# First three experts cast straight into their slots, first rows gathered by index, no rows of zeros

**Profiler page.** How to read it: one execution, slowest core, us unless ns; L and a number is a source line. 1 busy time by engine, 2 the same in 40 slices (tenths; PEclk the granted TensorE clock), 3 DMA queues, 4 the chain that set the end, 5 groups by cost and what they waited for, 6 DMA issues and landing times.

```text
span 1625.4 us, 34914 instructions; the slowest of 8 cores (1594.5 to 1625.4 us)
## 1 busy us (share of the span) xinstructions
PE 1170.9 (72%) x11562; PEld 901.2 (55%) x11562; DVE 890.8 (55%) x2115; ACT 776.1 (48%) x1244; POOL 657.9 (40%) x833
## 2 busy tenths in 40 slices
PE   2899899961777677685368888888627887778553
PEld 2788687741666565564245555554416665566342
DVE  2567677763333333232458898888543433333378
ACT  2455455440444344333447877777413444444353
POOL 3011433335244344333255455444343544444562
PEclk9999999985799799797599998899858999999765
DMA  9999899995999799795999975556857999999595
GB/s 164 223 170 182 140 153 130 163 179 158 297 318 333 215 318 311 234 324 185 282 146 157 152 147 133 114 105 118 142 205 241 289 320 327 324 333 340 191 336 181
DMA packets 125075, 356.91 MB, mean 220 GB/s; under 512 B 40865, under 2 KB 51521, under 8 KB 117812
## 3 DMA queue, kind: packets, MB, share of 16 engines
q0 software_dynamic: 53648, 131.25, 44.1%
q1 hardware_dynamic: 71252, 223.44, 41.3%
HBM read 566.11 MB, written 161.48 MB: 448 GB/s over the span
## 4 chain that ended last, share of the span: by engine, by line
PE 32%; DMA 30%; DVE 17%; issue 11%; ACT 5%; POOL 4%; DVEq 1%; SPq 1%; ACTq 0%; POOLq 0%
DMA sb_stg<-wcat 10%; PE psb L1133 8%; PE psb L761 7%; DMA ys<-sb_yr 4%; DMA sb_arena<-wcat,sb_o_rw 4%; DMA sb_wov<-wcat,sb_o_rw 4%; DMA sb_y<-ys,sb_slot 3%; PE psb L773 3%; PE psb L1502 2%; PE psb L1156 2%; DVE sb_rp L1680 2%; DMA sb_arena<-w_in 2%; PE psb L1096 2%; PE psb L416 2%; PE psb L1553 2%
## 5 line engine op out<-in xcount | busy, mean ns | idle before, releaser
L761 PE MATMUL psb<-sb_xnA,sb_arena 128*128 128x256 bf16 (+1 forms) x1728 | 196.6, 274 | 22.2 <-DMA sb_arena<-w_in 13.1
L1012 DVE CAST sb_arena<-sb_stg 128x1024 bf16<-128x1024 f32 x93 | 65.4, 703 | 234.7 <-DMA sb_stg<-wcat 234.3
L761 PEld LDWEIGHTS psb<-sb_xnA,sb_arena 128*128 128x128 bf16 x1728 | 164.4, 101 | 45.7 <-issue 26.4
L1133 PE MATMUL psb<-sb_xT,sb_arena 128*128 128x160 bf16 x2048 | 163.5, 240 | 15.9 <-DVE sb_hd L1250 9.8
L1133 PEld LDWEIGHTS psb<-sb_xT,sb_arena 128*128 128x128 bf16 x2048 | 149.8, 101 | 31.5 <-issue 30.6
L1250 DVE TENSOR_TENSOR sb_hd<-psb,sb_sil 128x256 bf16<-128x256 f32 (+1 forms) x128 | 58.2, 455 | 159.9 <-PE psb L1133 138.2
L1133 PE MATMUL psb<-sb_xU,sb_arena 128*128 128x128 bf16 x1056 | 75.9, 238 | 67.3 <-DMA sb_arena<-wcat,sb_o_rw 65.4
L1188 ACT ACTIVATE sb_xT<-psb 128x1024 bf16<-128x1024 bf16 x64 | 65.5, 1024 | 119.5 <-PE psb L1096 119.5
L156 POOL DMA_INDIRECT sb_xo<-xs,sb_o_rx x64 | 68.4, 1069 | 132.4 <-PE psb L1096 119.4
L1133 PEld LDWEIGHTS psb<-sb_xU,sb_arena 128*128 128x128 bf16 x1056 | 70.9, 108 | 79.6 <-issue 77.0
L1014 ACT ACTIVATE sb_arena<-sb_stg 128x1024 bf16<-128x1024 f32 x93 | 97.7, 1050 | 29.1 <-DMA sb_stg<-wcat 28.9
(11 more groups left out here) (229 smaller groups left out, 2712.2 us busy)
## 6 DMA issues: line engine op xcount, KB each, us to landing
sb_stg<-wcat SPq DMA_DIRECT2D x186, 512.0 KB
wb<-wcat POOLq DMA_DIRECT2D x99, 512.0 KB, 16.1
sb_arena<-wb SPq DMA_DIRECT2D x33, 1024.0 KB, 12.5
ys<-sb_yr SPq DMA_DIRECT2D x64, 512.0 KB
sb_arena<-wb SPq DMA_DIRECT2D x33, 512.0 KB, 12.7
sb_xg<-xs SPq DMA_DIRECT2D x64, 256.0 KB, 14.2
sb_h<-xT POOLq DMA_DIRECT2D x8, 1024.0 KB, 31.3
xs<-sb_zrow SPq DMA_DIRECT2D x1, 8192.0 KB, 113.6
```

The source lines that it names most:

```text
L761: mm = nc.tensor.matmul(ph(bank, half, n), lhsT=wcol(j, c, part), rhs=xn[ti % 2][:, c, :n], start=(c == 0), stop=(c == NCH - 1))
L1012: nc.vector.tensor_copy(out=out, in_=in_).then_inc(S("castd"), 1)
L1133: mm = nc.tensor.matmul(ps[:, bank * 512 + f * n:bank * 512 + (f + 1) * n], lhsT=w_[:, col:col + 128], rhs=x_[:, c, 0:n], start=(c == 0), ...
```

**Starting point.**

- time, median of 3 runs: 1640.65 us (1622.18 to 1662.21)
- the profiled execution: 1627.75 us, span 1625.4 us (core 4, the slowest)
- busy: PE, DVE, ACT, POOL: 72%, 55%, 48%, 40% of the span
- MoE 0, 409 to 760 us: PE busy 259.5 us of 351, DMA share 0.89
- stream, 830 to 1170 us: PE busy 279.5 us of 340, DMA share 0.75
- MoE 1, 1223.5 to 1530 us: PE busy 242.4 us of 306.5, DMA share 0.90
- write of zeros to `xs`: 1 transfer, 8192 KB, 113.6 us from issue to landing

**Reference program.**

```python
h = h + short_conv_mixer(rms_norm(h, conv_norm_g[0]), conv_w_in[0], conv_w[0], conv_w_out[0])
h = h + hierarchical_moe(rms_norm(h, ffn_norm_g[0]), ...)
k_band, v_band = shared_kv(h, kv_norm_g, w_kv, pos)
h = h + sliding_window_attention(rms_norm(h, attn_norm_g[0]), w_q[0], w_o[0], sinks[0], k_band, v_band, pos)
h = h + hierarchical_moe(rms_norm(h, ffn_norm_g[1]), ...)
h = rms_norm(h, final_norm_g)

def hierarchical_moe(xn, ...):
    ...
    # top-1 of 4 groups, then top-2 of the 8 experts in it; combine is (T, 32) with 2 nonzeros per row
    for e in range(N_EXPERTS):
        hdn = jax.nn.silu(t @ w_gate[e]) * (t @ w_up[e])
        out = out + (hdn * combine[:, e:e + 1]) @ w_down[e]
```

**Patch.** The zeros are no longer written. `load_x`, the first rows of an m unit, moves from a plain transfer issued by SP to an indirect gather issued by GpSimd; its index table `r_main` sends empty rows out of bounds, where they are skipped, and three VectorE memsets clear the three row buffers once per layer. Experts 0 to 2 of each layer are no longer copied: GpSimd loads them from the float32 weights with a cast on the way, near the end of the stage before. In layer 1 experts 8, 16 and 24 are copied in their place, and so no longer cast from `stg`. For the last tile of a layer the slot arithmetic is done by VectorE, in paired instructions, in place of ten on GpSimd. The gather of overflow unit 0's weights moves from ahead of the barrier to behind the first row gathers. In the stream stage `wo` and `wk`/`wv` change places in `arena`.

```diff
-COPIED = [[0, 1, 2] + [e for e in range(5, NE, 2) if e not in (13, 23)], [0, 1, 2] + list(range(3, NE, 2))]
+COPIED = [[e for e in range(5, NE, 2) if e not in (13, 23)], [e for e in range(3, NE) if e % 2 or e in (8, 16, 24)]]
...
                 pool.wait_ge(S("table"), 2 * table + 1)
-                gather(arena[:, 3, :], o_rw[table][:, 0:1], wcat_d[table][:], NE * 128 - 1).then_inc(S("wo0"), 16)
             for name, n in waits:
...
+        def slots_dve(l, d, B):
...
+            V(nc.vector.tensor_tensor(out=T("tt"), in0=T("pos"), in1=row(c_turn, 32), op=ALU.mult))
+            V(nc.vector.scalar_tensor_tensor(out=T("val"), in0=T("pos"), scalar=128.0, in1=row(c_rest, 32), op0=ALU.is_ge, op1=ALU.mult))
+            done()
+            V(nc.vector.tensor_tensor(out=T("tt"), in0=T("tt"), in1=row(c_delta, 32), op=ALU.add))
+            V(nc.vector.tensor_tensor(out=T("val"), in0=T("val"), in1=T("pos"), op=ALU.add))
+            done()
+            V(nc.vector.scalar_tensor_tensor(out=T("tt"), in0=T("pos"), scalar=float(CAP), in1=T("tt"), op0=ALU.is_ge, op1=ALU.mult))
+            V(nc.vector.tensor_tensor(out=T("val"), in0=T("val"), in1=row(c_base, 32), op=ALU.add))
+            done()
+            V(nc.vector.tensor_tensor(out=T("val"), in0=T("val"), in1=T("tt"), op=ALU.add))
+            done()
+            nc.vector.tensor_tensor(out=B["pick"][:, 0:nb, :, :], in0=B["sel"][:, 0:nb, :, :],
+                                    in1=T("val").unsqueeze(2).to_broadcast([128, nb, 2, 32]), op=ALU.mult).then_inc(S("pick"), 1)
...
             elif i == g["slots"]:
+                if last_tile(l, d):
+                    slots_dve(l, d, B)
                 dve.wait_ge(S("gex"), D_ + 1)
...
-            if i == STAGE[l]["slots"]:
+            if i == STAGE[l]["slots"] and not last_tile(l, d):
...
-                if l == 0 and bb == 0:
-                    pool.wait_ge(S("zero"), 16)
...
+            V(nc.vector.tensor_scalar(out=O["em"], in0=cnt[l][:], scalar1=c_p, scalar2=float(1 << 20), op0=ALU.is_le, op1=ALU.mult))
...
+            V(nc.vector.scalar_tensor_tensor(out=r_main[:], in0=O["em"], scalar=c_p, in1=c_base, op0=ALU.add, op1=ALU.add))
...
+        def load_first(l, e):
+            nc.gpsimd.dma_start(out=arena[:, gm(l, e) % 3, :], in_=wcat_d[l][e * 128:(e + 1) * 128, :]).then_inc(S("w%d" % e), 16)
...
-                    nc.sync.dma_start(out=xs[0:4096, :].rearrange("(a p) d -> p a d", p=128),
-                                      in_=zrow[:].bitcast(U16).unsqueeze(1).to_broadcast([128, 32, D])).then_inc(S("zero"), 16)
-                    for e in range(3):
-                        sp.wait_ge(S("jval"), NS - 8 + 2 * e + 2)
-                        load_copied(0, e, 0)
-                        load_copied(0, e, 1)
...
+                        for e in range(3):
+                            if k == NS - 8 + 2 * e + 3:
+                                pool.wait_ge(S("jval"), k - 1)
+                                load_first(0, e)
...
                 def load_x(e):
                     g = gm(l, e)
-                    sp.wait_ge(S("turn"), turn_id[("m", l, e - 3)] + 1 if e >= 3 else 0)
-                    nc.sync.dma_start(out=xg[g % 3][:].bitcast(U16), in_=xs[e * 128:(e + 1) * 128, :]).then_inc(S("xg%d" % (g % 3)), 16)
+                    pool.wait_ge(S("turn"), turn_id[("m", l, e - 3)] + 1 if e >= 3 else 0)
+                    gather(xg[g % 3][:].bitcast(U16), r_main[:, e:e + 1], xs[:], NSLOT - 1).then_inc(S("xg%d" % (g % 3)), 16)
...
                 def moe_pool():
                     for name, n in rows_landed(l):
                         pool.wait_ge(S(name), n)
-                    pool.wait_ge(S("clearx"), 2 * l + 2)
-                    for t in range(2):
-                        load_xh(t)
+                    pool.wait_ge(S("clearx"), 5 * l + 1)
+                    load_xh(0)
+                    pool.wait_ge(S("clearx"), 5 * l + 3)
+                    for e in range(2):
+                        load_x(e)
+                    pool.wait_ge(S("clearx"), 5 * l + 4)
+                    load_x(2)
+                    gather(arena[:, 3, :], o_rw[l][:, 0:1], wcat_d[l][:], NE * 128 - 1).then_inc(S("wo0"), 16)
+                    pool.wait_ge(S("clearx"), 5 * l + 5)
+                    load_xh(1)
                     for i in range(NX):
...
+                            if kk < K and seq[kk][0] == "m" and seq[kk][1] + 3 < NE:
+                                load_x(seq[kk][1] + 3)
...
                 def moe_dve():
-                    for b in xh:
+                    for b in [xh[0]] + [xg[gm(l, e) % 3] for e in range(3)] + [xh[1]]:
                         nc.vector.memset(b[:].bitcast(F32), 0.0).then_inc(S("clearx"), 1)
...
+                        if k == 8 * (NT - 1) + 16:
+                            pool.wait_ge(S("proj"), last_rope(NT - 1) + 1)
+                            pool.wait_ge(S("vproj"), NT)
+                            load_first(1, first_in(0))
+                            load_first(1, first_in(1))
+                        if k == 8 * (NT - 1) + 34:
+                            pool.wait_ge(S("oproj"), 4 * (NT - 1))
+                            load_first(1, first_in(2))
```

More of the change, by code:

```diff
@@ L82, in wait_ge @@
             self.eng.wait_ge(sem, n)
-SOFT = {"x", "xh", "yh", "win", "wout", "zero", "sc", "sd", "cp", "w", "xo", "wo", "yo", "wk", "wv", "ya", "yb", "cs", "tab", "wq", "woa", "fy", "wx"}
-COPIED = [[0, 1, 2] + [e for e in range(5, NE, 2) if e not in (13, 23)], [0, 1, 2] + list(range(3, NE, 2))]
+SOFT = {"x", "xg", "xh", "yh", "win", "wout", "zero", "sc", "sd", "cp", "w", "xo", "wo", "yo", "wk", "wv", "ya", "yb", "cs", "tab", "wq", "woa", "fy", "wx"}
+COPIED = [[e for e in range(5, NE, 2) if e not in (13, 23)], [e for e in range(3, NE) if e % 2 or e in (8, 16, 24)]]
 PIECE = 128 * 6144 // 3
@@ L191, in build_program @@
         o_rw = [sb(es, "o_rw", [128, NOV[0]], I32)] * 2
+        r_main = sb(es, "r_main", [128, 32], I32)
         r_tail = sb(es, "r_tail", [128, 8], I32)
@@ L447, in rows_pe, with last_tile, V, done @@
             mm.then_inc(S("rowsT"), 1)
+        def last_tile(l, d):
+            return d == len(TILES[l]) - 1
+        def slots_dve(l, d, B):
+            nb, D_ = TILES[l][d][1] // 128, tile_id(l, d)
+            T = lambda k: B[k][:, 0:nb, :]
+            row = lambda ap, w: ap.unsqueeze(1).to_broadcast([128, nb, w])
+            def V(ins):
+                nrv[0] += 1
+                ins.then_inc(S("rv"), 1)
+            def done():
+                dve.wait_ge(S("rv"), nrv[0])
+            V(nc.vector.tensor_tensor(out=T("tt"), in0=T("pos"), in1=row(c_turn, 32), op=ALU.mult))
[11 more added lines that the diff above has]
+                                    in1=T("val").unsqueeze(2).to_broadcast([128, nb, 2, 32]), op=ALU.mult).then_inc(S("pick"), 1)
         def dispatch_dve(l, d, i, B, gi):
@@ L567, in overflow_room @@
             for k, n in (("onesf", 128), ("cum", 32), ("le", 32), ("lc", 32), ("ce", 32), ("ej", 1), ("cp", 1), ("bj", 1), ("cn", 1), ("hi", 1),
-                         ("b128", 1), ("t1", 1), ("t2", 1), ("et", 32), ("four", 4), ("diag", 4 * NOV[l]), ("iv", NOV[l]), ("at", NOV[l]), ("aw", NOV[l])):
+                         ("b128", 1), ("t1", 1), ("t2", 1), ("em", 32), ("et", 32), ("four", 4), ("diag", 4 * NOV[l]), ("iv", NOV[l]), ("at", NOV[l]), ("aw", NOV[l])):
                 O[k] = f[:, at:at + n]
@@ L692, in phase_conv @@
                 cw = sb(st, "cw", [128, 8, 3], F32)
-                zrow = sb(st, "zrow", [128, D], BF16)
                 rstd = sb(st, "rstdA", [128, TW], F32)
@@ L717, in conv_sp @@
                         nc.sync.dma_start(out=es32[i], in_=sinkrow_d[i:i + 1, :]).then_inc(S("tab2"), 16)
-                    sp.wait_ge(S("zrow"), 1)
-                    sp.wait_ge(S("win7"), 16)
-                    nc.sync.dma_start(out=xs[0:4096, :].rearrange("(a p) d -> p a d", p=128),
-                                      in_=zrow[:].bitcast(U16).unsqueeze(1).to_broadcast([128, 32, D])).then_inc(S("zero"), 16)
-                    for e in range(3):
-                        sp.wait_ge(S("jval"), NS - 8 + 2 * e + 2)
-                        load_copied(0, e, 0)
-                        load_copied(0, e, 1)
                 def conv_pool():
@@ L880, in conv_dve @@
                     dve.wait_ge(S("cw"), 16)
-                    nc.vector.memset(zrow[:], 0.0).then_inc(S("zrow"), 1)
                     nc.vector.memset(u[:, :, 0:2], 0.0).then_inc(S("u_zero"), 1)
@@ L972, in wait_weights @@
                 def wait_weights(kind, i, part):
-                    if kind == "m" and i in COPIED[l]:
+                    if kind == "m" and i < 3:
+                        pe.wait_ge(S("w%d" % i), 16 * (l + 1))
+                    elif kind == "m" and i in COPIED[l]:
                         name, n = weights_at(l, i, part)
@@ L1016, in moe_sp @@
                 def moe_sp():
[L1017 to L1022, removed]
```

(14 more changed lines are left out.)

**Outcome.** Run time went up by 3.0%.

The changed kernel takes 1676.8 us (median of 4 runs, 1674.03 to 1693.47) against 1635.95 us for the kernel before on the same chip: ratio 1.0301, 95% interval 1.0249 to 1.0353. It is slower by 3.0%, where 1.2% faster than the 1640.65 us of the table had been forecast.

The account below looks back on a forecast made before the run. Transfers were taken to set the time where the change acts. Last-tile slots 5, rows first 9, later overflow weights -6 and fewer MoE 1 bytes 9 summed to 17 us saved; forecast 1621 us, range 1598 to 1646.

Parts of the forecast that it names:

- The 64 new gathers run with three units of lead: I take nothing.: First-row gathers in the expert stages: about 1.3 us of GpSimd each, issued three units ahead, counted as no gain or loss.
- The way to the other side: Expert stages: GpSimd waits for transposes ahead of stores and weight gathers; 0.4 us lost per unit gives 9 us lost, 1650 us.
- Transfers as what sets the time: Where the change acts, transfers set the time; inside an expert stage DMA engines are busy 90% at 296 GB/s.
- Three experts fewer to cast, 9 us in MoE 1: MoE 1 moves 4.5 MB less; 15 us if transfers alone set the pace, taken as 9 us saved.
- The start, 9 us saved and 6 given back: Start of both expert stages: rows requested first save 7 us in layer 0 and 2 in layer 1; later overflow weights cost 6.
- The giving back: Start of both expert stages: overflow weights for units 0 and 1, asked for later, cost 3 us of waiting in each layer.

**Why the prediction was wrong.**

**The main cause.** The kernel became slower because the gathers of first rows, about 1.3 us of GpSimd each, were put into GpSimd's in-order stream just ahead of the tail stores and the gathers of overflow weights. Two buffers hold these weights, and the next 3 MB can only be asked for once the matmuls of an overflow unit have freed one. GpSimd used to be mostly ready for that moment and asked 0.8 to 1.3 us after it (median by core, MoE 0). Now it waited for the transposes that free the row buffer, which end just before those matmuls, and then had the gather and the held-up tail store to issue first, 1.3 us each: it asked 2.5 us after. The delay lies in a loop (free the buffer, ask, transfer, matmul, free) that sets the pace of much of both expert stages. With the first rows alone put back on plain transfers the kernel took 1636.01 us, ratio 1.0002 to before, in place of 1.0301. With only this route put into the kernel before, the ratio was 1.0267. With the same wait for the transposes and idle fills in place of the gathers, no transfer added, it was 1.0234. No run has the gather without the wait, so how the 2.5 us divide between them is read from the trace and not measured by a change.

**"The 64 new gathers run with three units of lead: I take nothing."** This is the step that failed. The lead protects who needs the rows; it does not protect what stands behind the gather on its engine. Measured, the gathers cost 11.0 us in MoE 0 and 27.1 in MoE 1, 0.6 us for each of the 64. With the same gathers issued behind the weight gathers, 29 to 30 of these 38 us came back. GpSimd was busy 134 of 306.5 us in MoE 1, and that share hid that its idle time was the wait that kept the loop short.

**The way to the other side had the mechanism and the wrong size.** The prediction named just this, GpSimd waiting for each transpose ahead of its stores and weight gathers, with 0.4 us lost for each of 64 units and 1650 us. The trace of before held what was needed to see how much hangs on it: GpSimd's weight gathers begin with idle time released by TensorE, and the next overflow matmul waits for just that transfer. The loss was 0.6 us a unit, which in the same sum makes 21 us lost and not 9. The rest is the savings that did not come: with the first rows on plain transfers, so without this loss, the kernel should have been 17 us faster than before and was not faster at all (ratio 1.0002). Its first expert matmul came 3.2 us earlier and MoE 1 was 10.7 us shorter, but MoE 0 was 6.6 us longer and the stream stage 7.2. (The terms of the forecast add up to 1624 us; its last line says 1621, with no term for the difference.)

**Transfers as what sets the time.** The DMA share of 0.90 was read as a limit that would stay. For the kernel before there is support: on its slowest core the float32 pieces lead the chain of waits with 10% of the span. After the change they are gone from the chain, the share in MoE 1 on the slowest core is 0.80 and the stage 16.4 us longer in the median of the cores. What had kept the transfers nearly full was that they were asked for early enough; some 1.5 us later each time, they were not. Behind a long wait the clock was lower too: in the run with idle fills, after a wait of 5.12 us for such weights the granted clock was 0.50 (1.2 GHz) and 32 matmuls took 3.57 us; at 1.00 (2.4 GHz), with no wait ahead, they took 1.95.

**Three experts fewer to cast, 9 us in MoE 1: right in size.** With the first rows on plain transfers MoE 1 was 10.7 us shorter than before. In the kernel with the gathers issued later, putting back the copies and loads as before made MoE 1 9.9 us longer (on the four cores of one die). Whether the bytes or the casts saved it, no run tells. The forecast did not count the other side of this part. The three direct cast loads of 3 MB go into GpSimd's transfer queue among the scatters of the router's last tiles, and ScalarE then waited for these scatters (19.5 us on one core, 4.3 with the loads taken out). The stream stage was 12 us longer with these loads than without, and the part gave about nothing.

**The start, 9 us saved and 6 given back.** The barrier came 1.9 us earlier in layer 0, where 2.5 were forecast. From there to the first expert matmul it was 14.5 us (median of the cores) where it had been 16.9. A matmul 11 us behind the barrier and 7 us saved were forecast, from the core where that stretch was longest but one, 18.8 us. In layer 1, where 2 us were forecast, it was 13.0 in both kernels. The giving back was real in layer 0, but it was not the weights: the overflow rows stood behind 3 MB of weights in the queue, and TensorE waited for them 3.48 to 7.41 us on five of eight cores. The wait stayed on five cores with the first rows on plain transfers (4.00 to 6.90 us) and was on none where only their route was changed, so it belongs to the later gather of these weights. The Trainium skill, in "Perfetto Trace Analysis", section "DMA Instruction — SWDGE (GPSIMD)", says that the end shown for such an instruction is that of making its descriptors, not of moving the data. The trace agrees: an overflow-row gather shown as 1.00 us from 408.37 held its reader until 423.19.

**What stays open.** The kernel with the gathers issued later has expert stages near those of the one without them (336.5 and 298.3 us against 336.4 and 289.5), yet its ratio is 1.0174 and not 1.00. The remaining 6 to 9 us in MoE 1 may be GpSimd's time at its new place or the transfers. Its slowest core is 36 us above the median of the cores, where it is 15 in the kernel before. The excess is on the four cores of one die, and 37 us of TensorE's idle time on each of them in MoE 1 has no wait that the profile shows, against under 0.5 us on the other die. The changed kernel has the same on one die (25 us) and not on the other (0.2), and there too MoE 1 grew from 298 to 316 us, so the main cause stands without it. What this idle time is stays open, and so do the 6.6 us in MoE 0 beyond the wait for overflow rows.

**What to carry to other kernels.**

Before an in-order engine gets a further task, find what stands behind it there, and whether that waits for the engine or for something else: where the next instruction begins with idle time released by a buffer coming free, that idle time is reserved, however low the busy share. Find also what the new task itself waits for, since all that stands behind it waits along. Put new requests behind those that close a double-buffer loop, and price a delay by the number of turns of that loop. Small scatters and gathers that someone waits for should not share a queue with transfers of megabytes.

**What was not expected of the hardware.**

- Four fills of 192 columns with a wait after each held GpSimd 2.62 us, twice the 1.3 us of an indirect gather of 128 rows.
- Cast loads in the same software queue stretched the landing of 256 KB row scatters to 24.11 and 13.37 us in the chain of waits, where issues of the kind landed in 5.3 us in the median before.
- One added GpSimd gather of 1.3 us every second unit, in the kernel before and with nothing else changed, moved the median of the eight cores from 1611 us to 1655 with no change in what TensorE computes.
- On the cores of one die TensorE stood 23 to 37 us in MoE 1 with no wait shown, in stops of up to 3.0 us, while the other die of the same execution had under 0.5 us of it.
